# Turning cached pages for the block compression in 32x32 blocks on VectorE, and another sequence in the key loop

### What does this kernel compute?

```python
def compress(k, pe, w1, w2):
    B, L = k.shape[:2]
    n = L // CMP_BLOCK
    blk = k[:, :n * CMP_BLOCK].reshape(B, n, CMP_BLOCK, N_KV_HEADS, HEAD_DIM) + pe[:, None, :]
    h = jax.nn.silu(jnp.einsum('bnjhd,jde->bnhe', blk, w1))
    return h @ w2
```

### What does the change do?

The page rows no longer pass through TensorE. SP loads each page so that partition 4j + n holds row j of block n of that page. VectorE turns the page in 32x32 blocks (turn_page, a transpose of 128x256 values out of SBUF, 16 in a round) straight into xt. A block turn stays within 32 partitions, so partition 32q + a of xt at second index i = 8c + b holds j = 8q + b and d = 32c + a. The sum over j and d has the same terms, in another grouping; w1 is laid to match, by 16 transfers of 32 partitions each (load_w1_parts), 8 on SP and 8 on ScalarE's queue. The positions pe are turned likewise on VectorE. ScalarE's copies of pages are gone, and its reads of the accumulation put the columns back in their former order.

A round on TensorE is now: parts 0 to 3, the accumulation, parts 4 to 7, the product with w2. VectorE in round n turns slots 0 and 1 of the next sequence after the previous accumulation, does split_lo, the product s1, and turns slots 2 and 3. The key and value rounds are one loop on VectorE.

In the key loop of the attention, VectorE's end_unit stands behind ranking, row sums and pooling, and load_rest serves tile t + 2, with one tile at t = 6. A constant C goes from 6 to 0; it only shifts the counts of one semaphore.

```diff
         flat_tmp = tmp[:, :, :].rearrange("p a c -> p (a c)")
-        penat = flat_tmp[0:CB, 384:640].rearrange("p (n d) -> p n d", n=2)
-        peT = flat_tmp[:, 640:704].rearrange("p (n j) -> p n j", n=2)
+        penat = flat_tmp[:, 384:640].rearrange("p (n d) -> p n d", n=2)
+        peT = flat_tmp[:, 640:896].rearrange("p (n i m) -> p n i m", n=2, m=4)
         s1z, s1g, s1 = flat_tmp[:, 0:P], flat_tmp[:, P:2 * P], flat_tmp[:, 2 * P:3 * P]
         flat_vc = vc[:, :, :].rearrange("p x d -> p (x d)")
...
             return cache[0].rearrange("n (e p) h d -> (n e) p h d", e=2)
+        def load_w1_parts(eng, w, chunks):
+
+            for c in chunks:
+                for g in range(4):
+                    eng.dma_start(w1[g * 32:g * 32 + 32, c * 8:c * 8 + 8, :],
+                                  w[0, g * 8:g * 8 + 8, c * 32:c * 32 + 32].rearrange("j d e -> d j e")).then_inc(w1_in, 16)
+
...
                     pg = sp.snap(regs[g], min_val=0, max_val=NPHYS - 1)
                     sp.dma_start(dst[:, slot, g, :],
-                                 cache[0, bass.ds(pg, 1)].rearrange("o p h d -> p (o h d)")).then_inc(landed[slot], 16)
+                                 cache[0, bass.ds(pg, 1)].rearrange("o (n j) h d -> j (o n) (h d)", n=4)
+                                 ).then_inc(landed[slot], 16)
             gate_unit = w_in_unit(C_GA)
             load_unit(0, 0, gate_unit(0), first=True)
...
-            sp.dma_start(w1[:, :, :], cmp_w1_k[0].rearrange("j d e -> d j e")).then_inc(w1_in, 16)
+            load_w1_parts(sp, cmp_w1_k, (0, 1))
...
-                    reached(sp, t_ready[1], turned + slot)
+                    reached(sp, page_turned, turned + slot)
                     load_pages(cache, b * NPG + slot * 4, slot, stage, page_in)
...
-                    sp.dma_start(w1[:, :, :], cmp_w1_v[0].rearrange("j d e -> d j e")).then_inc(w1_in, 16)
+                    load_w1_parts(sp, cmp_w1_v, (0, 1))
                 load_sequence(cache, 1, kv * 32 + 1)
                 with sp.Fori(1, NB // 2) as r:
...
-        def spread(eng, par, slot, half):
-
-            dst = xt[:, par, :, 0:P].rearrange("p j (h n) -> p h n j", h=NKV)
-            dst = dst[:, :, slot * 16 + half * 8:slot * 16 + half * 8 + 8, :]
-            src = pb[4 + half][:, :].rearrange("p (h n j) -> p h n j", h=NKV, j=CB)
-            if half == 0:
-                return eng.tensor_copy(dst, src)
-            return eng.activation(dst, src, ACT.Copy)
+        def turn_page(dve, par, slot, g):
+
+            at = (slot * 4 + g) * 8
+            return dve.transpose(
+                xt[:, par, :, at:at + 8].rearrange("p i (h n) -> p h i n", h=NKV), stage[:, slot, g, :])
         halves = (slice(0, HALF), slice(HALF, ROWS))
...
             pe.wait_ge(x_lo, KD + 1)
-            def turn_pages(fill, slot):
-
-                pe.wait_ge(page_in[slot], fill * 64 + 64)
-                for half in range(2):
-                    pe.wait_ge(t_evac[half], fill * 4 + (slot + 1))
-                    for h in range(NKV):
-                        for g in range(2):
-                            last = pe.transpose(pb[4 + half][:, (h * 2 + g) * P:(h * 2 + g + 1) * P],
-                                                stage[:, slot, half * 2 + g, h * HD:(h + 1) * HD], ident[:, :])
-                    last.then_inc(t_ready[half], 1)
-
             def compress_sequence(kv, r, par, new_w1=False):
                 n = r * 2 + (kv * NB + par)
                 fill = r + kv * 4
-                for slot in range(4):
-                    turn_pages(n, slot)
-                    unit(pe, par, fill, x_passes, banks_of[par], 2 * slot, 8)
-                    if slot < 3:
-                        unit(pe, par, fill, x_passes, banks_of[par], 2 * slot + 1, 8)
+                for part in range(4):
+                    unit(pe, par, fill, x_passes, banks_of[par], part, 8)
                 width = P
                 if new_w1:
-                    pe.wait_ge(w1_in, 16 + 16 * kv)
+                    pe.wait_ge(w1_in, 256 + 256 * kv)
                     pe.wait_ge(pe_placed, 1)
                     width = P + 2
-                for half in range(2):
-                    pe.wait_ge(t_evac[half], n * 4 + 5)
+                pe.wait_ge(page_turned, n * 4 + 4)
                 for j in range(CB):
                     last = pe.matmul(pb[6][:, 0:width], w1[:, j, :], xt[:, par, j, 0:width],
                                      start=(j == 0), stop=(j == CB - 1))
                 last.then_inc(acc_ready, 1)
-                unit(pe, par, fill, x_passes, banks_of[par], 7, 8)
+                for part in range(4, 8):
+                    unit(pe, par, fill, x_passes, banks_of[par], part, 8)
                 pe.wait_ge(s1_ready, n + 1)
                 pe.wait_ge(c2_evac, n + 1)
                 if kv == 0:
...
                 act.sem_inc(spilled[b], 1)
-            act.activation(xt[:, 0, :, P:P + 2].rearrange("p j n -> p n j"), peT, copy).then_inc(pe_placed, 1)
+            act.wait_ge(pe_turned, 1)
+            for n in range(2):
+                last = act.activation(xt[:, 0, :, P + n], peT[:, n, :, 0], copy)
+            last.then_inc(pe_placed, 1)
+
+            hidden_rows = pb[6][:, 0:P].rearrange("p (g h n) -> p h g n", h=NKV, n=4)
...
-
-            def compress_sequence(kv, r, par, new_w1=False):
+                act.drain()
+
+            def compress_sequence(kv, r, par, new_w1=False, ends_keys=False):
                 n = r * 2 + (kv * NB + par)
                 fill = r + kv * 4
-
-                def out_pages(slot):
-                    act.wait_ge(t_ready[1], n * 4 + (slot + 1))
-                    spread(act, par, slot, 1).then_inc(t_evac[1], 1)
-
-                out_pages(0)
-                out_pages(1)
-
-                first = kv + par == 0 and isinstance(r, int) and r == 0
-                if not first:
-                    split_hi(act, 1 - par, fill + par, first=True)
-                out_pages(2)
-                out_pages(3)
-                if first:
-                    split_hi(act, 1, 0, first=True)
+                split_hi(act, 1 - par, fill + par, first=True)
+                if new_w1 and kv == 0:
+                    load_w1_parts(act, cmp_w1_k, (2, 3))
                 act.wait_ge(acc_ready, n + 1)
                 if new_w1:
                     bias_of_pe(kv)
-                act.activation(s1z, pb[6][:, 0:P], ident_f, bias=pe_bias[:, kv:kv + 1])
-                act.activation(s1g, pb[6][:, 0:P], sigm, bias=pe_bias[:, kv:kv + 1]).then_inc(z_ready, 1)
+                act.activation(s1z.rearrange("p (h g n) -> p h g n", h=NKV, n=4), hidden_rows, ident_f,
+                               bias=pe_bias[:, kv:kv + 1])
+                act.activation(s1g.rearrange("p (h g n) -> p h g n", h=NKV, n=4), hidden_rows, sigm,
+                               bias=pe_bias[:, kv:kv + 1]).then_inc(z_ready, 1)
+                if ends_keys:
+                    load_w1_parts(act, cmp_w1_v, (2, 3))
                 act.wait_ge(spilled[par], fill + 1)
                 out_tile(sig[:, par, :], par, fill, r * 2 + (T_GA + kv * 8 + par))
                 reached(act, c2_ready, n + 1)
...
...
             for kv in range(2):
                 compress_sequence(kv, 0, 0, new_w1=True)
                 compress_sequence(kv, 0, 1)
-                with act.Fori(1, NB // 2) as r:
+                with act.Fori(1, NB // 2 - 1) as r:
                     for par in range(2):
                         compress_sequence(kv, r, par)
+                compress_sequence(kv, NB // 2 - 1, 0)
+                compress_sequence(kv, NB // 2 - 1, 1, ends_keys=kv == 0)
             split_hi(act, 1, 8)
...
-                if 6 <= t < K_END - 3:
-                    load_rest(cache_slc_k, t + 3 - W_END, 8 - (t + 3) % 2)
+                if 6 <= t < K_END - 2:
+                    load_rest(cache_slc_k, t + 2 - W_END, 8 - t % 2)
                 if t == K_END - 1:
                     move_low(6, slice(0, 512), K_END - 1)
                     turned_hi(pTw, 5, WPG, 1)
...
-            def compress_sequence(kv, r, par, first=False):
-                n = r * 2 + (kv * NB + par)
-
-                def out_pages(slot):
-                    dve.wait_ge(t_ready[0], n * 4 + (slot + 1))
-                    spread(dve, par, slot, 0).then_inc(t_evac[0], 1)
-
-                out_pages(0)
-                out_pages(1)
-                if not first:
-                    split_lo(dve, 1 - par, r + (kv * 4 + par))
-                out_pages(2)
-                out_pages(3)
-                if first:
-                    split_lo(dve, 1, 0)
+            def turn_slots(n, par, slots):
+
+                for slot in slots:
+                    dve.wait_ge(page_in[slot], n * 64 + 64)
+                    for g in range(4):
+                        last = turn_page(dve, par, slot, g)
+                    last.then_inc(page_turned, 1)
+
```

(77 more changed lines are left out.)

1 line of the change is left out of this document (removed).

### What does the profiler show before the change?

How to read it: one execution, slowest core, us unless ns; L and a number is a source line. 1 busy time by engine, 2 the same in 40 slices (tenths; PEclk the granted TensorE clock), 3 DMA queues, 4 the chain that set the end, 5 groups by cost and what they waited for, 6 DMA issues and landing times.

```text
span 1749.7 us, 35708 instructions
## 1 busy us (share of the span) xinstructions
PE 1699.4 (97%) x13797; PEld 1650.8 (94%) x13797; DVE 737.5 (42%) x1169; ACT 582.3 (33%) x830; POOL 166.0 (9%) x320
## 2 busy tenths in 40 slices
PE   7999999999999999999999999999999999999996
PEld 6999999999999998988999988889999999999996
DVE  4333223322111215454444545664353444455675
ACT  4433333332122223333342233353232333333431
POOL 0000000000000000000000145145100100000000
PEclk9999999999999999999999999999999999999998
DMA  9555655536645422222322846466533454577783
GB/s 283 157 155 148 188 162 151 143 109 192 180 140 155 128 78 80 78 60 67 85 60 60 247 100 162 126 163 173 139 91 84 151 143 134 149 209 208 207 247 100
DMA packets 354277, 249.10 MB, mean 142 GB/s; under 512 B 16893, under 2 KB 336835, under 8 KB 353378
## 3 DMA queue, kind: packets, MB, share of 16 engines
q1 hardware_dynamic: 330114, 205.28, 41.8%
q0 software_dynamic: 15104, 38.81, 7.2%
q10 hardware_dynamic: 8960, 3.68, 0.9%
HBM read 229.50 MB, written 27.03 MB: 147 GB/s over the span
## 4 chain that ended last, share of the span: by engine, by line
PE 89%; DVE 4%; DMA 2%; ACT 2%; DVEq 1%; issue 1%; ACTq 1%; SPq 0%
PE bank L687 16%; PE bank L688 15%; PE bank L689 15%; PE bank L770 7%; PE bank L1111 4%; PE bank L1112 3%; PE bank L1113 3%; PE bank L703 3%; PE bank L704 3%; PE bank L705 3%; PE bank L750 3%; PE bank L899 2%; DVE wl L675 2%; ACT wh L670 1%; DMA w1p<-in_cmp_w_v 1%; PE bank L880 1%
## 5 line engine op out<-in xcount | busy, mean ns | idle before, releaser
L687 PE MATMUL bank<-xh,wh 128*128 128x260 f32 x1952 | 567.4, 291 | 1.0 <-DVE wl L675 0.6
L688 PE MATMUL bank<-xl,wh 128*128 128x260 f32 x1952 | 554.5, 284 | 0.0
L689 PE MATMUL bank<-xh,wl 128*128 128x260 f32 x1952 | 553.8, 284 | 0.0
L675 DVE TENSOR_TENSOR wl<-wst,wh 128x2048 fp32r<-128x2048 f32 (+1 forms) x141 | 288.9, 2049 | 369.5 <-ACT wh L670 369.3
L687 PEld LDWEIGHTS bank<-xh,wh 128*128 128x128 f32 x1952 | 370.7, 190 | 2.7 <-DVE wl L675 1.0
L689 PEld LDWEIGHTS bank<-xh,wl 128*128 128x128 f32 x1952 | 370.8, 190 | 0.0
L688 PEld LDWEIGHTS bank<-xl,wh 128*128 128x128 f32 x1952 | 370.7, 190 | 0.0
L670 ACT ACTIVATE wh<-wst 128x2048 fp32r<-128x2048 f32 (+1 forms) x141 | 243.1, 1724 | 130.6 <-PE bank L689 108.9
L703 PE MATMUL bank<-xh,wh 128*128 128x260 f32 x512 | 155.2, 303 | 1.2 <-DVE wl L675 1.2
L1111 PE MATMUL bank<-xh,wh 128*128 128x264 f32 (+1 forms) x512 | 147.3, 288 | 0.0
L704 PE MATMUL bank<-xl,wh 128*128 128x260 f32 x512 | 145.2, 284 | 0.0
(11 more groups left out here) (319 smaller groups left out, 2331.5 us busy)
## 6 DMA issues: line engine op xcount, KB each, us to landing
wst<-in_w_in SPq DMA_DIRECT2D x77, 1024.0 KB, 5.7
wst<-in_w_out SPq DMA_DIRECT2D x32, 1024.0 KB, 6.1
stage<-in_cache_cmp_k SPq DMA_DIRECT2D x128, 128.0 KB, 2.2
stage<-in_cache_cmp_v SPq DMA_DIRECT2D x128, 128.0 KB, 2.1
merge_gates<-sig POOLq DMA_DIRECT2D x32, 260.0 KB, 2.5
sig<-merge_gates POOLq DMA_DIRECT2D x32, 260.0 KB, 2.9
wst<-in_w_up_pool SPq DMA_DIRECT2D x16, 512.0 KB, 4.3
wst<-in_w_up_nsa SPq DMA_DIRECT2D x16, 512.0 KB, 4.2
```

The lines of the kernel that those rows point to most:

```text
L675: dve.tensor_tensor(wl[:, b, 0:k], wst[:, b, 0:k], wh[:, b, 0:k].bitcast(F32), ALU.subtract).then_inc(w_lo[b], 1)
L687: pe.matmul(bank[:, 0:HALF], wh[:, b, k, :], hi[:, rows], start=(at == 0), stop=False)
L688: pe.matmul(bank[:, 0:HALF], wh[:, b, k, :], lo[:, rows], start=False, stop=False)
L689: last = pe.matmul(bank[:, 0:HALF], wl[:, b, k, :], hi[:, rows], start=False, stop=end)
```

### What were the times without the change?

| | us |
|---|---|
| median of 3 runs | 1753.22 (1752.02 to 1753.84) |
| the profiled execution's own time | 1751.24 |
| its span, first to last instruction | 1749.7 |
| TensorE busy in the span | 1699.4 (97%) |
| VectorE busy | 737.5 (42%) |
| ScalarE busy | 582.3 (33%) |
| mean granted TensorE clock | 0.991 of full |

### Faster or slower?

The kernel now needs 3.2% less time.

The kernel after takes 1697.4 us (median of 4 runs, 1695.66 to 1698.31) against 1753.17 in the same comparison (4 runs), a ratio of 0.9681 with a 95% interval of 0.9665 to 0.9698: 55.8 us less. The prediction was 1701.5, with 51.7 less. The profiled execution took 1695.66, its span is 1693.9.

The account below looks back on a forecast made before the run. TensorE was taken to bound the kernel, busy 1699.4 of 1749.7 us. -52.2 + 4.6 + 2 - 6.1 = -51.7 from 1751.24 gives 1699.5, with 1.98 added 1701.5 us; range 1695 to 1708, with two rivals 1690 to 1716.

Parts of the forecast that it names:

- Turning leaves TensorE's line: Compression stage: the page transposes leave TensorE, 3.48 us less a sequence, -52.2 us over 15 sequences.
- VectorE hides it: Compression stage: 16 turns of 0.40 us and 2.5 of other work, 8.9 of a 19.04 us period, stay hidden.
- The place where cover ends: Compression stage: VectorE's slack of 7 us for turning slots 2 and 3 is used up at 1.3 us a turn.
- the slower rival: Compression stage: VectorE sets the period from 1.25 us a turn on; about 1807 us at 1.5; chance 0.05.
- First sequence: Start of compression: TensorE waits for w1, landing at 40.0, and its clock falls; +4.6 us, bounds -1 and +8.6.
- The seam: Change from key to value weights: w1's load lands late, 2 us of waiting added, bounds 0 and 6.
- The rival of late weights: Start and seam: w1's pieces come at half rate, about 5 us more at each; 1711, up to 1716; chance 0.13.
- Key loop: Sample attention: TensorE's five waits for khl all go, -5.6 us; with 0.5 for stage8r -6.1, bounds -3 and -6.6.
- values' part: Attention behind the key loop: TensorE's wait of 2.32 us for stage8r shortens by 0.5.
- VectorE becomes the bound: Compression stage: turns too slow to hide, period 26.5 us at 1.5 a turn; about 1807 us; chance 0.05.
- The freed time is filled: Compression stage: pages in four strided parts land late, the period stays 22.5 us; 1753.7, no change; chance 0.02.
- More gained: Start and seam: w1 lands at 37, clock kept, no wait at the seam; 1694 us, or 1691; chance 0.08.

Follow-up runs that it names:

- a_four: The kernel after with each slot's pages turned four times into the same place; 1799.83 us in a single execution.
- a_twice: The kernel after with each slot's pages turned twice into the same place; 1699.31 us, ratio 0.9704.
- a_again: The kernel after, unchanged, run once more as a measure on the same chip as other runs; 1696.91 us, ratio 0.9693.
- b_pages: The kernel before with only the row order of the page loads changed to that of the kernel after; 1750.22 us in a single execution, beside 1751.56.
- a_one_w1: The kernel after with w1 fetched in one request for each kind, in its former layout; 1692.16 us, ratio 0.9668.
- a_nokeys: The kernel after with the key-loop edits undone, so the page turning alone; 1707.21 us against 1750.75, ratio 0.9749.
- b_keys: The kernel before with the key-loop edits alone (end_unit behind pooling, load_rest one tile later); 1742.48 us against 1750.75, ratio 0.9952.
- b_order: The kernel before with only VectorE's end_unit moved behind pooling, loads left as they were; 1742.08 us against 1752.07, ratio 0.9944.
- b_pieces: The kernel before with w1 in 16 pieces of 32 partitions, all on SP, in its old layout; 1750.84 us in a single execution, beside 1751.56.
- a_ports: The kernel after with SP loading w1's pieces of partitions 0 to 63 and ScalarE's queue those of 64 to 127; 1695.78 us, ratio 0.9684.

### Why the prediction held, step by step

**Turning leaves TensorE's line: right, mis-sized by 5%.** Predicted -3.48 a sequence, measured -3.64 and -3.61. The transposes' 3.48 fits; the other 0.15 lies in the accumulation, which takes 7.15 instead of 7.30. Over the fifteen sequences from the end of the first to the end of the last, -54.8 instead of -52.2 (341.95 before; 287.75 after, 0.6 of it the seam's wait). Why an accumulation is 0.15 shorter was not isolated: in the kernel before, transposes stood ahead of its neighbours and xt had another stride.

**VectorE hides it: right.** Taken 0.40 a turn, measured 0.334. The value is half of the dense 128x512 operation, so runs of four elements cost nothing beside dense rows, and the strided copy was no guide. The Trainium skill ("Vector Engine (DVE) Microarchitecture Reference", the reshape front-end) has one element per cycle per lane; the estimate of 0.27 us plus overhead made from it agrees with 0.334. The place where cover ends was put at 1.3 us a turn by the order of the work, and the slower rival began at 1.25, where VectorE fills the old period of 22.5. By the prediction's own 2.5 us of other work the new period of 19.04 is full from (19.04 - 2.5) / 16 = 1.03 us on, so cover ends sooner than it said. The runs do not place it closer: a_four, at 1.46 for each turn of the kernel after, is beyond all three, and a_twice, at (15.02 - 2.5) / 16 = 0.78, inside.

**First sequence: this is the term that was mis-sized.** Predicted +4.6, measured +8.7, just over its upper bound of 8.6: its end is 44.08 + 10.04 + 5.76 + 0.2 = 60.1 us, against 51.42. It varies: in a_again the second accumulation begins at 64.36 instead of 65.81, which makes it +7.2. The clock's part was right (10.04 - 7.32 = 2.7; 1.8 in a_again). The landing was not: 44.08 against 40.0. Of the 5.3 us between it and the old landing at 38.8 the row order of the pages accounts for about 2.5 (b_pages), the pieces for 1.3 to 1.9 (a_one_w1), and the rest is that SP comes to w1 at 32.31 and not at 31.07 as in b_pages, with a later start and slower issues ahead of it. The prediction had looked at the pages' bytes, which stay the same, and not at the time that SP takes to issue one.

**The seam: right in kind.** Predicted 2 us of waiting, bounds 0 and 6, measured 0.6 and 0.3 in two profiles (1.1 in a_nokeys, 1.2 in a_twice). The rival of late weights had 5 us more at each place: at the start 4.1 more came, but only 1.3 to 1.9 of that by its cause, the pieces; at the seam nothing came.

These three make -45.5, and the prediction's three -45.6. That they meet is luck: errors of -2.6, +4.1 and -1.4 cancel.

**Key loop: right in mechanism, short by 2.2.** All five waits went, as predicted, but the loop is 7.8 shorter, not 5.6. A wait costs more than its idle time. In the kernel before, the stretch between two scores with the wait of 1.55 takes 6.64 us (1021.80 to 1028.44); in the kernel after the same stretch takes 4.68, 1.96 less. TensorE's timeline shows where the other 0.41 lies. The score behind the wait, before, and the same score in the kernel after:

```profile
1026.60 0.28 PE L689 MATMUL bank<-xh,wl 128*128 128x260 f32 x1
1028.44 1.34 PE L987 MATMUL bank<-khl,qm 128*128 128x512 f32 x4 [1.55 <-DVE khl L1724]
1029.61 1.03 PE L970 MATMUL bank<-ident,stage 128*128 128x128 f32 x8
```

```profile
980.67 0.28 PE L694 MATMUL bank<-xh,wl 128*128 128x260 f32 x1
980.79 1.09 PE L974 MATMUL bank<-khl,qm 128*128 128x512 f32 x4
981.72 1.04 PE L957 MATMUL bank<-ident,stage 128*128 128x128 f32 x8
```

Without a wait the score begins 0.12 us behind the start of the matmul ahead of it, which is 0.16 before that one's recorded end; idle time is counted from that end, so 0.16 us of lost overlap are not in it. And the four matmuls of the score take 1.17 us to the next transposes instead of 0.93. The waits of 0.65 to 1.89 us all show the same 0.41, and so does the score at 1021.80, which has no recorded idle time. That makes 5.6 + 6 x 0.41 = 8.1; in the kernel after one score (1028.86, above) loses 0.2 of it, and 7.9 is left, against 7.8 measured. Why the four matmuls follow each other more slowly behind a wait is not shown.

In the values' part 0.5 was predicted and 1.5 came; the wait for stage8r went from 2.3 to 1.6 and so makes 0.7 of it. The rest was not isolated, and this part differs by 0.9 between two profiles of the kernel after (113.9 and 113.0 us).

**Not in the sum.** 1.5 us ahead of the pooling map. It is 10.7 or 9.2 in the profiles without regard to the edits: 10.7 in b_keys, which has the new key loop, and 9.2 in b_pages, which leaves the attention as it was. So nothing ties it to the change.

**The rivals.** "VectorE becomes the bound" needed four turns for one. "The freed time is filled" is out: TensorE waits for no turned page. "More gained" (1694) failed at its first condition, w1 at 37. The 4.1 us by which the whole gain exceeds the forecast lie behind the compression stage: 2.2 in the key loop, 1.0 in the values' part, 0.1 up to the fold and 1.5 ahead of the pooling map, less 0.7 in the tail.

### What carries over to other kernels?

- Work that leaves the bounding engine is worth its piece of the chain, not its busy sum (3.48 a sequence here, where the busy records gave 4.2), as long as the engine that takes it has slack at the right moment; turning everything twice shows in one run whether it has.
- When the loop gets shorter, look at what it used to hide: here a load that was in time by 2 us came 9 us late. For such a load count the time that the queue takes to issue what stands ahead of it, and how many partitions each request covers.
- An engine in order should do what needs no one ahead of what waits for another: moving one call behind the pooling took 7.3 us out of the key loop by itself (b_order).

### What did the runs show of the hardware?

- A 32x32 block turn of 128x256 f32 values within SBUF takes 0.334 us back to back on VectorE, 1.3 ns an element of a partition, with a destination in runs of 16 bytes.
- The order of rows in a page's request changed its issue on SP from 0.33 to 0.54 us and its landing from 2.1 to 2.5 us, with the same 1 KB rows in the same number.
- While w1 for the keys came in requests to 32 partitions, 198 to 261 GB/s moved at a DMA share of 1.06 to 1.23 (kernel after, a_again, b_pieces, a_ports); while it came in one to 128 partitions, 289 to 314 at 1.05 to 1.08 (kernel before, b_pages, a_one_w1). The Trainium skill ("SBUF — State Buffer", the DMA port swizzle) has ranges of 32 partitions, and of 64 from partition 0, on half of the ports; the slower rate agrees, though not with a full half, while page and weight loads run beside them. The Trainium skill ("SBUF — State Buffer", "Can I just issue two DMAs to hit both halves?") says that two transfers at once on different halves measured only 6% over a single one. The seam of a_ports does not bear that out for this mixture: 218 and 243 GB/s became 283 and 302. The measurement decides here.
- TensorE's granted clock fell to 0.50 (1.2 GHz) in the wait of 9.1 us and cost 2.7 us behind it. In a_four it was 0.50 behind waits of 4.0 us. Waits of 0.3 to 1.9 us left no trace in the windows' clock.
- Each wait of TensorE in the key loop cost 0.41 us more than its recorded idle time: 0.16 of overlap with the matmul ahead, and 0.24 to 0.25 in the four matmuls behind it.
